# Order of the conv norm's statistics and normalisations in head 0, and of the last gate units

## The diff under test

The 16 aggregations and the addition of epsilon move ahead of head 0's first block on VectorE. VectorE's normalisations come in pairs behind blocks 1, 2 and 3 of head 0 (before: three each behind blocks 2 and 3). ScalarE's pairs come behind the Silus of blocks 1, 2, 3 and 4 of head 0 (before: 2, 3, 4 and block 0 of head 1). The last eight gate units of parts 5 and 6 go slot by slot on TensorE and ScalarE.

```diff
-           (2, 3), (3, 3), (0, 4), (1, 4), (2, 4), (3, 4), (0, 5), (1, 5), (0, 6), (1, 6), (2, 5), (3, 5), (2, 6), (3, 6)]
+           (2, 3), (3, 3), (0, 4), (1, 4), (2, 4), (3, 4), (0, 5), (0, 6), (1, 5), (1, 6), (2, 5), (2, 6), (3, 5), (3, 6)]
...
 (TensorE, and the same on ScalarE)
-            for p in (5, 6):
-                gate(0, p)
-                gate(1, p)
-            for p in (5, 6):
-                gate(2, p)
-                gate(3, p)
+            for s in range(4):
+                gate(s, 5)
+                gate(s, 6)
...
 (ScalarE)
                     head_gate(h, b)
-                    if h == 0 and b >= 2:
-                        conv_norm(4 + 2 * b)
-                        conv_norm(5 + 2 * b)
-                    if h == 1 and b == 0:
-                        conv_norm(14)
-                        conv_norm(15)
+                    if h == 0 and b:
+                        conv_norm(6 + 2 * b)
+                        conv_norm(7 + 2 * b)
...
                 head_gate(h, 4)
                 if h == 0:
-                    conv_norm(12)
-                    conv_norm(13)
+                    conv_norm(14)
+                    conv_norm(15)
...
 (VectorE)
+            conv_norm_scale()
             for h in range(8):
                 for b in range(4):
...
                     head_mix(h, b)
-                    if h == 0:
-                        if b == 0:
-                            conv_norm_scale()
+                    if h == 0 and b:
                         if b == 1:
                             conv_norm_shift()
-                        if b >= 2:
-                            for f in range(3 * b - 6, 3 * b - 3):
-                                conv_norm(f)
+                        for f in range(2 * b - 2, 2 * b):
+                            conv_norm(f)
                     if h == 1 and b == 0:
                         conv_norm(6)
                         conv_norm(7)
```

## What the kernel has to compute

```python
h = _rmsnorm(x, norm_g)
z = h @ w_in
a_val, a_gl, a_gate, b_u, b_v, b_gate = jnp.split(
    z, [W_A, 2 * W_A, 3 * W_A, 3 * W_A + W_B, 3 * W_A + 2 * W_B], axis=-1)
a_in = a_val * jax.nn.sigmoid(a_gl)
a_seq = jnp.concatenate([conv_buf, a_in], axis=1)
a_conv = _depthwise_conv_valid(a_seq, conv_w, conv_b)
a_out = jax.nn.silu(_layernorm(a_conv, a_ln_g, a_ln_b)) * jax.nn.silu(a_gate)
new_buf = a_seq[:, -(CONV_WIDTH - 1):]
vn = _layernorm(b_v, b_ln_g, b_ln_b)
vc = vn.reshape(n, t // chunk_len, chunk_len, B_HEADS, B_HEAD_DIM)
gated = _spatial_gate(vc, w_s, b_s).reshape(n, t, W_B)
b_out = b_u * gated * jax.nn.silu(b_gate)
y = x + jnp.concatenate([a_out, b_out], axis=-1) @ w_out
```

## The kernel as it stood

| | |
|---|---|
| times, median of 3 (us) | 519.79 (518.3 to 617.96) |
| the profiled execution's own time (us) | 520.61 |
| its span, slowest core (us) | 519.1 |
| spans of the 8 cores (us) | 515.9 to 519.1 |
| TensorE matmul busy | 503.5 us, 97% |
| VectorE busy | 300.8 us, 58% |
| ScalarE busy | 176.4 us, 34% |
| GpSimd busy | 90.9 us, 18% |
| granted TensorE clock, mean of the core | 0.995 |
| chain of waits, share of TensorE | 89% |

### Its profile

The page is one execution under the profiler, slowest core; times in us unless marked ns, Lnnn a source line. Parts: engine busy times, 40 slices in busy tenths (PEclk is TensorE's granted clock), DMA queues, the critical chain, the costliest instruction groups (busy, mean ns, idle before and its releaser), DMA issues.

```text
span 519.1 us, 9202 instructions; the slowest of 8 cores (515.9 to 519.1 us)
## 1 busy us (share of the span) xinstructions
PE 503.5 (97%) x3306; PEld 287.7 (55%) x3339; DVE 300.8 (58%) x638; ACT 176.4 (34%) x257; POOL 90.9 (18%) x121
## 2 busy tenths in 40 slices
PE   8899999999999999999999999999999999999995
PEld 3589545666767766655544454455454444444443
DVE  1545437124585699867588787776675333434534
ACT  4568642111111111144243645547441011111112
POOL 2114211018044080031122200020100000001000
PEclk9899999999999999999999999999999999999999
DMA  7996979908345281450012669969222655535652
GB/s 233 324 326 165 201 187 128 182 10 148 45 83 83 32 141 25 80 86 13 1 52 35 93 89 195 125 90 154 42 41 43 209 153 143 144 131 146 186 160 82
DMA packets 49808, 62.39 MB, mean 120 GB/s; under 512 B 36059, under 2 KB 36491, under 8 KB 49219
## 3 DMA queue, kind: packets, MB, share of 16 engines
q1 hardware_dynamic: 43843, 45.25, 33.7%
q0 software_dynamic: 5632, 16.25, 20.8%
q10 hardware_dynamic: 288, 0.29, 0.2%
HBM read 60.16 MB, written 11.13 MB: 137 GB/s over the span
## 4 chain that ended last, share of the span: by engine, by line
PE 89%; DMA 3%; ACT 2%; issue 2%; DVE 2%; SPq 0%; POOL 0%; POOLq 0%; DVEq 0%; ACTq 0%
PE pp L369 28%; PE pp L414 21%; PE pp L525 20%; PE pp L454 11%; PE pp L428 4%; DMA s_wst<-w_in 2%; PE pp L353 1%; DMA s_yt<-s_Y 1%; ACT s_Y L708 1%; PE pp L479 1%; PE pp L537 1%; PE pp L335 1%; PE pp L407 0%; ACT s_sl L719 0%; PE pp L508 0%
## 5 line engine op out<-in xcount | busy, mean ns | idle before, releaser
L369 PE MATMUL pp<-s_xT,s_ring 128*128 128x512 bf16 (+2 forms) x1069 | 174.6, 318 | 5.3 <-DVE s_xT L871 2.3
L369 PEld LDWEIGHTS pp<-s_xT,s_ring 128*128 128x128 bf16 x1088 | 93.2, 98 | 81.7 <-issue 5.6
L414 PE MATMUL pp<-s_ring,s_xT 128*128 128x512 bf16 x384 | 85.0, 379 | 0.0
L414 PEld LDWEIGHTS pp<-s_ring,s_xT 128*128 128x128 bf16 x384 | 54.1, 144 | 26.1
L525 PE MATMUL pp<-s_WO,s_mixA 128*128 128x512 bf16 x232 | 55.9, 379 | 0.5 <-issue 0.2
L525 PE MATMUL pp<-s_WO,s_mixB 128*128 128x512 bf16 x237 | 56.2, 379 | 0.2
L652 ACT ACTIVATE s_th<-pp 128x512 f32<-128x512 f32 x32 | 19.1, 598 | 108.7 <-PE pp L414 108.7
L892 DVE SCALAR_TENSOR_TENSOR s_X<-s_th,pp 128x256 bf16<-128x256 f32 x64 | 24.0, 416 | 48.9 <-ACT s_th L652 48.9
L751 ACT ACTIVATE s_yjunk<-s_yb 128x1024 bf16<-128x1024 f32 (+1 forms) x16 | 16.9, 1057 | 89.7 <-DVE s_yb L1085 89.7
L906 DVE TENSOR_SCALAR s_T<-s_Wl,s_M 128x384 bf16<-128x384 bf16 x128 | 41.4, 398 | 0.0
L1289 POOL TENSOR_SCALAR s_rowsf<-s_X 32x2048 f32<-32x2048 bf16 x6 | 32.2, 5372 | 48.0 <-DVE s_aS L887 47.6
(11 more groups left out here) (136 smaller groups left out, 513.7 us busy)
## 6 DMA issues: line engine op xcount, KB each, us to landing
s_xf<-x SPq DMA_DIRECT2D x16, 512.0 KB, 14.9
s_ring<-w_in POOLq DMA_DIRECT2D x16, 512.0 KB, 6.8
s_yb<-x SPq DMA_DIRECT2D x16, 512.0 KB, 5.3
y<-s_yb SPq DMA_DIRECT2D x15, 512.0 KB, 3.8
s_wst<-w_in SPq DMA_DIRECT2D x4, 1024.0 KB, 17.5
s_WO<-w_out POOLq DMA_DIRECT2D x8, 512.0 KB, 9.0
s_vW<-w_in POOLq DMA_DIRECT2D x4, 512.0 KB, 9.6
s_st<-st SPq DMA_DIRECT2D x4, 480.0 KB, 13.8
```

The source lines that it names most:

```text
L369: ins = pe.matmul(out=bk[:, j * 512:j * 512 + n], lhsT=ring[:, s, k, j * 128:(j + 1) * 128], rhs=xT[:, k, col:col + n], start=(k == 0), st ...
L414: ins = pe.matmul(out=bk[:, j * 512:(j + 1) * 512], lhsT=xT[:, k, 2 * u + j:SEQ:PH], rhs=w, start=(k == 0), stop=(k == 7))
```

## Measured

About level: a run takes 0.16% less time than it did.

The kernel after takes 518.02 us (median; 518.77 before). The ratio to before is 0.9984, 95% interval 0.9978 to 0.9990: faster by 0.8 us (0.5 to 1.1 us), less than 2%, and clear of the measurement's spread. One of the 22 executions of each kernel took some 618 us (in the kernel after with the cores of one die at a granted clock of 0.82 to 0.84) and stands outside this comparison. The profiled execution took 518.63 us; the spans of its cores run from 514.4 to 517.1 us (before 515.9 to 519.1 us).

A forecast was written before the change was run, and what follows sets the result against it. TensorE was taken to bound the kernel, busy 503.5 of 519.1 us. Gains of 0.5 (head 0), 0.5 (layer-norm wait) and 0.2 us (gates) summed to 1.2 us, at most 2.0; forecast 518.0 us, range 516.4 to 520.0.

The forecast's parts named there:

- The head 0 term: TensorE's 1.04 us wait at 293.40 for the third block's spatial PSUM pair: 0.5 us of it counted as gained.
- The head 2 term: TensorE's 0.74 us wait at 316.70, behind the first layer-norm Silu and its product: shrinks to about 0.2, 0.5 us gained.
- The gates term: At the last gates, the sample convolution takes a PSUM pair freed by a 16-column gate: its 0.2 us wait goes.
- The case against: Head 0: ScalarE's pairs ahead of three Silus free PSUM pairs later, TensorE waits 1 to 2 us more, giving 521.
- The clock: TensorE's granted clock on the page before: claimed 0.9 or more in every slice.

## Review

### Why the prediction was right, and which term was mis-sized

The forecast was a small gain, 518.0 us in a range of 516.4 to 520.0, within 2%. Measured were 518.02 us, 0.8 us under before (ratio 0.9984, interval 0.9978 to 0.9990). The sum that stood behind it was 1.2 us, made of 0.5 us in head 0, 0.5 us at head 2 and 0.2 us at the gates.

**The main cause.** The gain comes from moving the 16 aggregations ahead of head 0. In that place they fill 1.79 us in which VectorE stood idle; GpSimd's power starts 3.30 us behind the first spatial product (282.77 and 279.47) instead of 7.50 us (287.46 and 279.96), and VectorE's wait of 1.64 us for it goes. That wait had made the transfer of a spatial result late, and TensorE stood 0.8 to 0.9 us for its PSUM pair. With the aggregation moved alone the kernel took 517.23 us, ratio 0.9972 (0.9961 to 0.9984), and TensorE's stream through the heads, from the first spatial product to the output projection, fell from 119.25 to 117.85 us (medians of the 8 cores): 1.4 us, where the whole change took 0.65 us off it.

**What gave part of it back.** ScalarE's pair of normalisations (2.37 us) ahead of the third block's Silu. The prediction saw this: it put that Silu near 290 and counted only half of a 1.04 us wait as gained. Measured from the first spatial product, the Silu started 9.8 us behind it (289.27 and 279.47 on core 7), where the prediction had 10.0, and 0.55 us of wait stayed. With ScalarE's pairs put back alone, in the changed kernel, the wait was gone in all cores and the heads took 117.8 us instead of 118.6, the kernel 517.35 us. VectorE's new pairs changed nothing that the traces show (117.8 us with them, 117.85 us without).

**The head 0 term, 0.5 us.** It had nearly the right size, from a wait that was read too long. The 1.04 us at 293.40 stand in a trace that lacks the first matmul behind the wait (31 of 32 records), and that matmul's 0.22 us were counted as wait; on core 7, whose trace is complete there, the same wait is 0.82 us. Of these 0.82 us 0.55 stayed, so the wait gave 0.27 us. Another 0.15 us came from a gap that was not in the sum: the spatial product ahead of it had waited for the PSUM pair of the third block. Together that is 0.4 us, as much as the transfer of the spatial result came earlier (11.57 us behind the first spatial product before, 11.16 us after); the prediction had said 0.3 to 0.6 us.

**The head 2 term, 0.5 us: the mis-sized one.** The prediction took the 0.74 us wait at 316.70 to be the kernel's, and shrank it to 0.2 us. It was that of one core in one execution. The other seven cores have at most 0.2 us in the same view, and in the kernel with the gates' order alone changed, whose heads are those of before, no core waits for it. Core 4 had the slowest DMA transposes. ScalarE's first Silu behind them is, on core 4 and then on core 7 of the kernel before:

```profile
309.75 4.24 ACT L719 ACTIVATE s_sl<-s_yt,s_vec 128x1024 bf16<-128x1024 bf16 x2 [1.40 <-DMA s_yt<-s_Y]
```

```profile
306.25 4.23 ACT L719 ACTIVATE s_sl<-s_yt,s_vec 128x1024 bf16<-128x1024 bf16 x2
```

The transposes had started at 302.44 and 300.44, so the Silu came 7.3 us behind them on core 4 and 5.8 us on core 7. The other cores fall in between in order: 6.6 to 6.8 us on the three cores where TensorE's step from the spatial product to the next block is 0.2 to 0.35 us longer than the usual 0.45 us (0.9 us longer on core 4), 5.8 to 5.9 us on the four cores where it is not. That slow transposes make the wait is read from this order and was not tested by a run. With the change the transposes start 1.3 us earlier behind the first spatial product (22.5 and 21.15 us), and not 0.7 us; ScalarE comes to the Silu 6.7 us behind their start on all eight cores, whether they took 5.3 or 6.7 us, and no core has the wait. So the step was right in kind, but four cores of eight had nothing to gain at that place. On core 7 only a gap of 0.15 us stood earlier in head 1, which went with the change. So the heads gave 0.65 us in the median core and not 1.0, and the whole 0.8 us timed (0.95 us by the stretches) and not 1.2.

**The gates term, 0.2 us.** It held. With the new order of the gates alone the wait was gone in every core and TensorE took 1.15 instead of 1.4 us from the row sums, which follow the gates, to the next projection; the timed ratio, 0.9997 (0.9987 to 1.0006), can't tell that from nothing.

**The case against, 521 us.** It named the right mechanism, ScalarE's pairs ahead of the Silus, but with the aggregation moved too this cost 0.8 us, less than the 1.4 us that the aggregation gave. With the pairs of ScalarE and VectorE moved and the aggregation left where it was, the kernel took 523.74 us, ratio 1.009. The two parts do not add up: the pairs cost 4.7 us in one company (1.3 to 1.7 us of it by a lower clock of TensorE behind the waits) and 0.8 us in the other. In the first, ScalarE waits 6.00 us for VectorE's shift before it does the pair, and the Silu behind can't pass it.

**The clock.** The prediction said that the page before shows a granted clock of 0.9 or more in every slice. The second of its 40 slices has 8 tenths (0.87 on average from 13 to 26 us); this lies in the start-up, which the change does not touch, and bears on no term.

That 518.0 met the measured time so closely is in part luck: the sum started from 519.0, the middle of two executions, and would have given 517.8, while the median of before over 22 executions is 518.8; too high a start and too large a sum offset each other.

### What to carry to other kernels

A small operation that starts a chain through another engine (here 1.5 us on VectorE, then 2.93 us on GpSimd) is worth placing in an idle time ahead of the stage rather than behind the stage's first product: here that gave 1.4 us. What depends on the chain's end should stand on an in-order engine behind the work that is already due: ScalarE's normalisations behind the Silu of the third block cost nothing that the traces show, ahead of it they cost 0.8 us, and 4.7 us together with VectorE's when the chain was late. And a wait that is to carry a term of the sum should be compared with a second core: here one of the two was in core 4's trace alone, and the other was 0.22 us too long there, as the count of matmuls in its row (31 where there are 32) tells.

### What the runs showed of the hardware

Waits of TensorE can cost more than their length. With ScalarE's and VectorE's pairs moved and the aggregation left where it was, TensorE stood 2.88 us and then 0.8 to 0.9 us, with 0.61 us of work between. On the slowest core the granted clock then fell to 0.54 for 3.5 us, and in the 8 cores two blocks took 8.4 to 8.8 us instead of 7.07: 1.3 to 1.7 us on top of the 3.7 to 3.8 us waited. Whether the longer wait would have done this without the second, no run shows. The single waits of 0.5 to 0.9 us at the same place in the kernels before and after left the clock at 1.00. In the kernel after the windows around its 0.55 us wait read, on core 7 (window; its length, then busy us and instructions of TensorE, its weight loads, VectorE, ScalarE, GpSimd; granted clock; DMA share; GB/s):

```profile
288.00:294.00 6.00, 5.46 (x46) 2.84 (x45) 3.99 (x8) 6.00 (x8) 0.58 (x1) 1.00 0.36 52
294.00:300.00 6.00, 6.00 (x35) 3.00 (x34) 5.13 (x12) 4.17 (x6) 0.00 (x0) 1.00 0.39 78
```
